# Adding expert rows to the residual in memory by an accumulating scatter, in a hybrid SSM and mixture-of-experts block

**Trace summary.** The page is one execution under the profiler, slowest core; times in us unless marked ns, Lnnn a source line. Parts: engine busy times, 40 slices in busy tenths (PEclk is TensorE's granted clock), DMA queues, the critical chain, the costliest instruction groups (busy, mean ns, idle before and its releaser), DMA issues. The chain is left out here.

```text
span 2780.9 us, 33709 instructions
## 1 busy us (share of the span) xinstructions
PE 2429.3 (87%) x11014; PEld 1972.0 (71%) x11015; DVE 1629.5 (59%) x1854; ACT 1191.1 (43%) x1268; POOL 374.6 (13%) x588
## 2 busy tenths in 40 slices
PE   5999999999999799869968994899999899998830
PEld 4888787878788577757757883688887678776620
DVE  5678668677756366527662214653546665656756
ACT  3666565556556222122221111543445555546631
POOL 3033315231400000000000001000000000100024
PEclk7999999999999899989989996899999999999975
DMA  7585666756565888868986554554658876779759
GB/s 121 150 202 170 182 191 197 216 169 183 142 162 175 249 240 256 253 200 268 280 247 197 189 192 180 213 215 183 240 211 306 315 285 241 278 280 335 290 203 356
DMA packets 518668, 623.17 MB, mean 224 GB/s; under 512 B 52272, under 2 KB 348208, under 8 KB 517040
## 3 DMA queue, kind: packets, MB, share of 16 engines
q1 hardware_dynamic: 476272, 464.38, 55.1%
q10 hardware_dynamic: 30048, 114.83, 10.4%
q0 software_dynamic: 12256, 42.80, 4.6%
HBM read 469.74 MB, written 152.18 MB: 224 GB/s over the span
## 5 line engine op out<-in xcount | busy, mean ns | idle before, releaser
L74 PE MATMUL a_ps<-h_hi,ring_hi 128*128 128x512 f32 x1152 | 455.8, 396 | 5.8 <-DVE ring_lo L124 3.4
L76 PE MATMUL a_ps<-h_hi,ring_lo 128*128 128x512 f32 x1152 | 450.9, 391 | 0.0
L75 PE MATMUL a_ps<-h_lo,ring_hi 128*128 128x512 f32 x1152 | 450.2, 391 | 0.0
L124 DVE TENSOR_TENSOR ring_lo<-ring_raw,ring_hi 128x1024 fp32r<-128x1024 f32 x208 | 255.1, 1230 | 215.4 <-ACT ring_hi L117 215.4
L2066 DVE TENSOR_TENSOR w_in_lo<-w_in_raw,w_in_hi 128x2048 fp32r<-128x2048 f32 x128 | 287.5, 2288 | 55.8 <-ACT w_in_hi L1996 55.8
L117 ACT CAST ring_hi<-ring_raw 128x1024 fp32r<-128x1024 f32 x208 | 217.1, 1044 | 211.5 <-PE s_ps_b L76 162.1
L74 PEld LDWEIGHTS a_ps<-h_hi,ring_hi 128*128 128x128 f32 x1152 | 217.5, 189 | 56.3 <-DVE ring_lo L124 5.4
L1996 ACT CAST w_in_hi<-w_in_raw 128x2048 fp32r<-128x2048 f32 x128 | 237.5, 1905 | 44.2 <-PEq L1625 27.6
L76 PEld LDWEIGHTS a_ps<-h_hi,ring_lo 128*128 128x128 f32 x1152 | 217.1, 188 | 46.8
L75 PEld LDWEIGHTS a_ps<-h_lo,ring_hi 128*128 128x128 f32 x1152 | 217.6, 189 | 44.7
L74 PE MATMUL e_ps_g<-w_in_hi,e_xt_hi 128*128 (+1 forms) x376 | 158.3, 421 | 51.4 <-DVE w_in_lo L2066 42.4
(11 more groups left out here) (385 smaller groups left out, 4688.6 us busy)
## 6 DMA issues: line engine op xcount, KB each, us to landing
ring_raw<-in_w_in_dram SPq DMA_DIRECT2D x144, 512.0 KB, 4.5
w_in_raw<-in_expert_w_gate_dram SPq DMA_DIRECT2D x32, 2048.0 KB, 8.3
w_in_raw<-in_expert_w_up_dram SPq DMA_DIRECT2D x32, 2048.0 KB, 13.7
w_down_raw<-in_expert_w_down_dram ACTq DMA_DIRECT2D x31, 2048.0 KB, 13.5
y_slots<-e_y ACTq DMA_DIRECT2D x47, 512.0 KB, 4.3
y_slots<-a_none SPq DMA_DIRECT2D x33, 512.0 KB, 6.0
ring_raw<-in_w_lru_out_dram SPq DMA_DIRECT2D x32, 512.0 KB, 6.0
ring_raw<-in_w_s_out_dram SPq DMA_DIRECT2D x32, 512.0 KB, 5.7
```

The costliest lines, as they stand in the source:

```text
L74: nc.tensor.matmul(out, l_hi, r_hi, start=start, stop=False)
L75: nc.tensor.matmul(out, l_hi, r_lo, start=False, stop=False)
L76: return nc.tensor.matmul(out, l_lo, r_hi, start=False, stop=stop)
L124: self.nc.vector.tensor_tensor(self.lo[:, slot, :, :], self.raw[:, slot, :, :], self.hi[:, slot, :, :].bitcast(F32), ALU.subtract).then_in ...
```

**Starting point.**

| what | value |
|---|---|
| median of three runs | 2781.39 us |
| profiled execution, its time and its span | 2782.7 us, 2780.9 us |
| TensorE busy over the span | 2429.3 us, 87% |
| TensorE busy, 2000 to 2300 us (expert tiles) | 281.64 of 300 us, granted clock 0.97, DMA share 0.75 |
| last stage, 2678 to 2781 us | TensorE 0, VectorE 61.0 us, GpSimd 51.8 us, DMA share 0.87, 336 GB/s |
| first instruction of the last stage (load of the gain) | 2681.28 us |
| zero fills of `y_slots` | 33 of 512 KB, 180.7 to 631.2 us |
| small VectorE operations behind the placement matmuls | 0.18 to 0.23 us each, a start every 0.22 to 0.26 us |

**Task.**

```python
# x: (1, 2048, 1024) float32 after both mixing branches; 32 experts, D_EXPERT = 512
def hierarchical_moe(h, ...):
    # top-1 of 4 groups, then top-2 of the 8 experts in it
    gate = p_g * (top_p / jnp.sum(top_p, axis=-1, keepdims=True))
    expert_id = g_idx[:, None] * EXPERTS_PER_GROUP + top_i
    # assignments sorted by expert, each expert padded to blocks of 128 slots
    def expert_block(args):
        tok, wt, e = args
        xb = h_pad[tok]
        y = (jax.nn.silu(xb @ w_gate[e]) * (xb @ w_up[e])) @ w_down[e]
        return y * wt[:, None]
    ...
    out = zeros.at[slot_tok].add(y)[:n_tok]

x = x + hierarchical_moe(rms_norm(x, norm_ffn), ...)
return rms_norm(x, norm_final)
```

**Modification.** Routing now computes three numbers per slot: the token, the row of its gate in a table of gates that is stored to memory, and the row of the residual `x2` that the result is added to (a spare row behind the residual for empty slots). The gather of a tile also gathers its 128 gates, and ScalarE scales by them where it copies from PSUM. GpSimd, instead of ScalarE, sends `y` off, by an indirect transfer that adds to `x2` in memory, and waits for its end before it goes on; the gather three tiles ahead is issued before that. The last stage gathers and adds nothing. The zero fills go, but for one of the spare rows.

```diff
@@ routing
-                step(ts_(idf[:, :], ps_i[:, 0, :], float(P), -1.0, ALU.mult, ALU.add))
-                step(tt_(idf[:, :], idf[:, :], ps_i[:, 1, :], ALU.add))
-                step(ts_(keep["ids"][:, 0:MAX_TILES], idf[:, :], 0.0, None, ALU.max))
+                step(ts_(idf[:, 0, :], code, -0.5, 0.5, ALU.add, ALU.mult))
...
+                step(ts_(of(SUM_ROW), idf[:, 3, :], -1.0, None, ALU.add))
@@ sync, routing
+                sp.wait_ge(steps, ALL_STEPS)
+                sp.dma_start(d["gate_tab"].rearrange("(p n) o -> p (n o)", p=P),
+                             keep["gates"][:, :, :].rearrange("p t k -> p (t k)")).then_inc(weights.gates_stored, 16)
@@ gpsimd, experts
+                pool.sem_inc(y_free, 1)
+                pool.wait_ge(weights.gates_stored, 16)
                 def gather(t):
                     if not isinstance(t, int) or t > 0:
                         pool.wait_ge(turned, t + 1)
+                        pool.wait_ge(gate_in, 16 * t)
+                        nc.gpsimd.tensor_copy(gate_of[:, bass.ds(t - 1, 1)], gate_row[:, :]).then_inc(gate_kept, 1)
+                        pool.wait_ge(gate_kept, t)
...
+                    nc.gpsimd.indirect_dma_start(out=gate_row[:, :], out_offset=None, in_=d["gate_tab"],
+                                                 in_offset=bass.IndirectOffsetOnAxis(ap=idc[:, GATE_ROW:GATE_ROW + 1], axis=0)).then_inc(gate_in, 16)
+
+                def add_rows(t):
+                    nc.gpsimd.tensor_copy(sum_row[:, :], ids[:, bass.ds(t, 1), SUM_ROW:SUM_ROW + 1].rearrange("p a c -> p (a c)")).then_inc(row_done, 1)
+                    pool.wait_ge(row_done, t + 1)
+                    pool.wait_ge(y_out, t + 2)
+                    pool.sem_inc(order, 1)
+                    nc.gpsimd.indirect_dma_start(out=d["x2"], out_offset=bass.IndirectOffsetOnAxis(ap=sum_row[:, :], axis=0),
+                                                 in_=y[:, :], in_offset=None, compute_op=ALU.add).then_inc(summed, 16)
+
+                def rows_added(t):
+                    pool.wait_ge(summed, 16 * t + 16)
+                    pool.sem_inc(y_free, 1)
 
                 gather(0)
                 gather(1)
-                with pool.Fori(0, tiles(pool) - 1) as t:
-                    gather(t + 2)
+                gather(2)
+                with pool.Fori(0, last_two) as t:
+                    gather(t + 3)
+                    add_rows(t)
+                    rows_added(t)
+                with pool.Fori(last_two, tiles(pool)) as t:
+                    add_rows(t)
+                    rows_added(t)
@@ scalar, experts
                 def take_y(t):
                     act.wait_ge(y_made, t + 1)
-                    act.wait_ge(y_sent, 16 * t + 16)
-                    nc.scalar.copy(y[:, :], ps_y[:, :]).then_inc(y_out, 1)
-
-                def store_y(t):
-                    act.wait_ge(y_out, t + 2)
-                    act.dma_start(d["y_slots"][bass.ds(t * P, P), :], y[:, :]).then_inc(y_sent, 16)
+                    act.wait_ge(gate_kept, t + 1)
+                    act.wait_ge(y_free, t + 1)
+                    nc.scalar.activation(y[:, :], ps_y[:, :], ACT.Copy, scale=gate_of[:, bass.ds(t, 1)]).then_inc(y_out, 1)
@@ last stage
-                    for k in range(2):
-                        nc.gpsimd.indirect_dma_start(out=yg[:, t % DEEP, k, :], ..., in_=d["y_slots"], ...)
...
-                    step(stt_(xt[:, b, :], yg[:, b, 0, :], keep["gates"][:, t, 0:1], xt[:, b, :], ALU.mult, ALU.add))
-                    stt_(xt[:, b, :], yg[:, b, 1, :], keep["gates"][:, t, 1:2], xt[:, b, :], ALU.mult, ALU.add).then_inc(combined, 1)
+                square(0)
+                square(1)
                 for t in tiles:
-                    if t + 1 < TOK_TILES:
-                        square(t + 1)
+                    if t + 2 < TOK_TILES:
+                        square(t + 2)
                     store(t)
```

More of the change, by code:

```diff
@@ L235, in front @@
         INPUTS = 16 * 11
-        FIRST_FILLED = 2 * SEQ // P
-        filled = sem("filled")
-        STORES = 2 * CBS
+        STORES = 2 * CBS + 1
         x_at = lambda t: tab[:, t - 2, :, :].rearrange("p q m -> p (q m)") if t in (2, 3) else xin[:, t % 2, :]
@@ L292, in store_u @@
                                      uo[:, :, :]).then_inc(u_sent, 16)
[L294 to L298, removed]
                 def pack_columns(b, lo, hi):
@@ L306, in constants @@
                         sp.wait_ge(prepared, 4)
+                        sp.dma_start(d["x2"][SEQ:SEQ + P, :].rearrange("p (a d) -> p a d", d=P),
+                                     none[:, :].unsqueeze(1).to_broadcast([P, D_MODEL // P, P])).then_inc(stored, 16)
                         for b in range(CBS):
@@ L359, in _ @@
                     constants(k)
-                    fill_slots(k)
                     if k == UNITS - 2:
@@ L376, in _ @@
                 sp.wait_ge(y_sent, 32 * UNITS)
-                sp.wait_ge(filled, 16 * (MAX_TILES + 1 - FIRST_FILLED))
             @block.tensor
@@ L1579, in place_tokens @@
         COUNT_STEPS = 25
+        ALL_STEPS = 62
         PART_TILES = T // LANE_PARTS
@@ L1613, in place_tokens @@
         lane_is, tile_is, tok_at, tok_high = weights.lane_is, weights.tile_is, weights.tok_at, weights.tok_high
-        row = sb("row", [P, 2])
-        idf = sb("idf", [P, MAX_TILES])
+        row = sb("row", [P, 3])
+        idf = sb("idf", [P, 4, MAX_TILES])
         past = sb("past", [P, E - 1])
@@ L1638, in _ @@
                 nc.gpsimd.iota(row[:, 1:2], pattern=[[1, 1]], base=1, channel_multiplier=1, **loose).then_inc(consts, 1)
-                pool.wait_ge(consts, 9)
+                nc.gpsimd.iota(row[:, 2:3], pattern=[[1, 1]], base=SEQ + 1, channel_multiplier=1, **loose).then_inc(consts, 1)
+                pool.wait_ge(consts, 10)
                 nc.gpsimd.memset(within[:, :, 0:1], 0.0).then_inc(consts, 1)
@@ L1644, in _ @@
                                         base=0, pattern=[[1, P]], channel_multiplier=-1).then_inc(consts, 1)
-                pool.wait_ge(consts, 12)
+                pool.wait_ge(consts, 13)
                 nc.gpsimd.tensor_tensor(tri[:, :], tri[:, :], ones[:, :], ALU.subtract).then_inc(consts, 1)
-                nc.gpsimd.iota(tok_high[:, :, :, :], pattern=[[1, T], [0, 2], [0, MAX_TILES]], base=0, channel_multiplier=0, **loose).then_inc(consts, 1)
+                nc.gpsimd.iota(tok_high[:, :, :, :], pattern=[[2, T], [1, 2], [0, MAX_TILES]], base=0, channel_multiplier=0, **loose).then_inc(consts, 1)
             @block.sync
@@ L1651, in _ @@
                 weights.load_first(sp, d)
+                sp.wait_ge(steps, ALL_STEPS)
+                sp.dma_start(d["gate_tab"].rearrange("(p n) o -> p (n o)", p=P),
+                             keep["gates"][:, :, :].rearrange("p t k -> p (t k)")).then_inc(weights.gates_stored, 16)
             @block.tensor
             def _(pe):
-                pe.wait_ge(consts, 14)
+                pe.wait_ge(consts, 15)
                 pe.wait_ge(steps, COUNT_STEPS)
@@ L1689, in largest @@
                     step(tt_(one_hot, order_key[:, :, 0:n], across(key_top[:, :], n), ALU.is_equal))
-                dve.wait_ge(consts, 14)
+                dve.wait_ge(consts, 15)
                 largest(logits[:, :, 0:G], G, 0, group[:, :, :])
@@ L1747, in _ @@
                 nc.vector.tensor_reduce(own_expert[:, 0:1], past[:, :], AX.X, ALU.add).then_inc(experts_ready, 1)
-                step(nc.vector.memset(keep["ids"][:, MAX_TILES:], 0))
+                step(nc.vector.memset(keep["ids"][:, MAX_TILES:, :], 0))
                 dve.wait_ge(placed, 1)
-                step(ts_(idf[:, :], ps_i[:, 0, :], float(P), -1.0, ALU.mult, ALU.add))
-                step(tt_(idf[:, :], idf[:, :], ps_i[:, 1, :], ALU.add))
-                step(ts_(keep["ids"][:, 0:MAX_TILES], idf[:, :], 0.0, None, ALU.max))
+                code, lane = ps_i[:, 0, :], ps_i[:, 1, :]
+                of = lambda i: keep["ids"][:, 0:MAX_TILES, i]
+                step(ts_(idf[:, 0, :], code, -0.5, 0.5, ALU.add, ALU.mult))
+                step(ts_(idf[:, 0, :], idf[:, 0, :], magic, None, ALU.add))
+                step(ts_(idf[:, 0, :], idf[:, 0, :], magic, None, ALU.subtract))
+                step(stt_(idf[:, 1, :], idf[:, 0, :], float(P), lane, ALU.mult, ALU.add))
+                step(ts_(of(TOKEN), idf[:, 1, :], -1.0, 0.0, ALU.add, ALU.max))
+                step(ts_(idf[:, 2, :], lane, float(N), None, ALU.mult))
+                step(tt_(idf[:, 2, :], idf[:, 2, :], code, ALU.add))
+                step(ts_(of(GATE_ROW), idf[:, 2, :], -float(N), 0.0, ALU.add, ALU.max))
+                step(ts_(idf[:, 3, :], idf[:, 1, :], 0.0, None, ALU.is_equal))
+                step(stt_(idf[:, 3, :], idf[:, 3, :], row[:, 2:3], idf[:, 1, :], ALU.mult, ALU.add))
+                step(ts_(of(SUM_ROW), idf[:, 3, :], -1.0, None, ALU.add))
                 dve.wait_ge(experts_ready, 1)
@@ L1757, in _ @@
```

(77 more changed lines are left out.)

**Effect.** The kernel now needs 1.1% less time.

The changed kernel takes 2751.01 us, the median of four runs (2748.12 to 2751.68); the kernel before, in the runs beside it, 2782.06 us. The ratio is 0.9887, 95% interval 0.987 to 0.9904: 31 us less, outside the forecast range by 2 us. The profiled execution has a span of 2749.4 us against 2780.9.

A forecast was written before the change was run, and what follows sets the result against it. The prediction took the expert tiles to be bound by TensorE, with the accumulation hidden there. Its terms, +6 + 9 - 26 - 1 = -12 us, gave 2769 us, range 2753 to 2792.

The forecast's parts named there:

- Expert tiles: the accumulation hides behind TensorE, -1: Expert stage: a 12.3 us accumulation fits before the next gather and costs nothing; ScalarE loses a wait, perhaps -1 us.
- Before the first gather, eight more operations and the store of the gate table, +6: Before the first gather: eight small VectorE operations, 1.8 us, and the gate table's store, about 4.3 us, add +6 us.
- After the last tile, an accumulation in place of a store, +9: After the last expert tile: accumulation instead of store, 12.3 - 4.3 us, and 1 us of issue, add +9 us.
- Last stage, -26: Last stage: a three-tile loop of 12.4 us saves 18 us over 15 tiles; with an earlier first tile, -26 us.
- The start-up: Start of the last stage: the first tile is done about 8 us sooner without gathers and additions.
- The slower side: Expert tiles: accumulation takes 20 us, gathers issue late, 47 tiles grow 1.2 us each, ending at 2825 us; slower 0.18.

**Why the prediction was wrong.**

The direction was right and the main cause too, fewer bytes and fewer additions in the last stage; the range (2753 to 2792 us, likeliest 2769) missed 2751.0 by 2 us, because the gain of the last stage was taken as 26 us and measured 37.9. Step by step, each with the us that it was to add:

**Expert tiles: the accumulation hides behind TensorE, -1.** That it hides held. It was estimated at 12.3 us, as a gather plus a store, and lands after 7.6. Between 1790 and 2680 us TensorE never waits for a DMA, and with the addition in the transfer left out (a plain scatter) the kernel took 2755.2 us, not less. It hides because the next gather is issued first: with the gather put behind the addition the kernel took 3192.6 us, with TensorE waiting 403 us for gathered rows. The profiles' -4.9 us is within the 7 us by which five executions of equal code differ here, so no gain of the expert stage is shown, and the -1 is not tested.

**Before the first gather, eight more operations and the store of the gate table, +6.** Measured +2.4. The operations were there, but the store of the 16 KB table was priced like a 512 KB store, 4.3 us, and landed in 1.4.

**After the last tile, an accumulation in place of a store, +9.** Measured +8.0, and that it came so near is luck. The accumulation was to land 8.0 us later than the store; the last one landed 3.5 us later, 6.1 us after its issue where the last store took 2.6. But from that landing to the last stage another 4.1 us passed, where it had been 0.4, and this nobody had priced; what fills them stays open. With a plain scatter the last transfer landed after 3.3 us and GpSimd's wait behind its issue fell from 8.7 to 5.5 us, so about 3 us are the addition in memory itself.

**Last stage, -26: the step that failed.** The prediction made the changed stage a loop over three tiles, load 4.5, store 4.5, square 1.3, product 1.3 and 0.8 for GpSimd in one row, 12.4 us or 4.1 per tile. The loop over three tiles was right, its length was not: the chain of waits shows that square and GpSimd's steps are no links of it. The square starts at 2710.31 us and the store is issued at 2710.32, so both run beside the store's landing. That is 2.1 us too much for three tiles. What remains is product 1.3, load 3.8 to 4.8 and store 2.6 to 5.5, on the mean 10.0 us for three tiles. 3.34 instead of 4.1 per tile is 11 of the 12 us that were missing. The start-up was priced right: products begin 2.6 us sooner than before on the clock, with a stage that starts 6.4 us later, 9 us in all against 8.

**The main cause.** The kernel is faster because the last stage took 61.7 us instead of 99.6, and both things taken out of it count. With the gathered transfers back alone it took 90.9 us: 34 MB have to move, and 25 of 40 slices of the stage read 410 to 423 GB/s. With the two additions back alone, in the old order, it took 79.8 us: 17 MB, 214 GB/s on the mean, are no limit there, but a load of 4.7 us and three VectorE operations of 1.3 make a loop for two tiles. In the kernel before the two met: beside the gathers the load landed after 6.9 us, and 6.9 + 3.9 = 10.8 us for two tiles is the 5.4 us per tile that it took. So by these spans, one execution each, taking away only the additions would have given 8.7 us and only the transfers 19.8, and both together gave 37.9; they are not two prices to be added. For the whole kernel a gain from taking the additions alone is not shown: with the gathers back it took 2787.5 us (median of ten), the kernel before in the same session 2782.4. On the saturated stretch the Trainium skill, DMA: Bandwidth & Descriptors, section Where 436 GB/s comes from, gives 435 GB/s as the ceiling of the fabric to SBUF and lets the memory side, about 358 GB/s, bind transfers between HBM and SBUF; the trace agrees with the first, as no slice of 2.4 us there is above 423, and not with the second, and the measurement decides.

**The slower side** (the accumulation takes 20 us and holds each tile) did not come: 7.6 us to landing in the median, 12.2 at most. It was priced at +1.2 us a tile; with the order turned round each tile waited 9.0 us.

**Not moved by the change.** With the 33 zero fills of 512 KB gone from the first stages, the DMA share between 180 and 631 us fell from 0.67 to 0.55, and TensorE's busy time there stayed at 440.2 us. Routing began at 1696.3 us instead of 1695.4, so no cost of the fills is shown.

**What to carry to other kernels.**

Before pricing a loop, write down which engine only starts an operation and goes on: the time of a started square or of a step on a third engine belongs to the loop only if the next link waits for its end. Where a stage both fills the DMA and has a serial chain with a load in it, take the chain with the landing time that the full DMA gives (6.9 us here, 4.7 without the gathers): here taking out the operations alone was worth 8.7 us, the transfers alone 19.8 and both 37.9. Remove a loop only after computing the next longest one (here one of 3.3 us a tile stood right behind another of 3.34). An accumulation in memory can replace a store, a gather and an addition, if whatever must not wait for it is issued first on its queue's engine.

**What the runs showed of the hardware.**

- An indirect transfer of 128 rows of 4 KB that adds to memory took 1.7 us more of all 16 DMA engines than the same one that overwrites (22.4% against 13.7% of 945 us in 47 tiles) and landed in 7.6 instead of 4.7 us (medians) beside the weight loads. Issuing it took GpSimd at least 1.58 us against 0.98. That is less than a gather and a store in a row, 12.3 us, by which it had been priced.
- Loads, gathers and stores together held 410 to 423 GB/s in 25 of 40 slices of 2.4 us of the last stage with the gathers back, with only one core at work. A 512 KB load then landed after 7.1 us, and after 4.7 without the gathers.
- ScalarE issued a store 0.01 us after it had started a square of 1.06 us.
- The last stage began 4.1 us after the last accumulation had landed, and 0.4 us after the last plain store of ScalarE in the kernel before. The cause is open.
- With the gather behind the addition, so with waits of 9 us in each tile, TensorE's granted clock fell from 0.97 to 0.84 over the expert stage and the same matmuls took 82 us longer, a fifth of the 441 us that this order cost.
- The expert tiles, in equal code, differed by up to 7 us between the profiled executions of five kernels (929.5 to 936.3). It lies in TensorE's busy time, 871.5 against 878.4 us for the same 3948 matmuls, at a granted clock of 0.98 against 0.97 over the stretch; why the clock differed stays open.
